# A hybrid decoder layer on eight cores: feed-forward with alternating taps, its first weights moved up, waits per tile; heads' inputs two pairs ahead, last copy by columns, squares paired

**Profile.** One profiled execution on the slowest core, in us unless ns is written; L12 is line 12 of the kernel. 1 busy time (PEld: TensorE's weight loads), 2 busy tenths in 40 slices (PEclk: granted clock), 3 DMA queues, 4 the chain that ended last, 5 costly groups with the idle time before them and its releaser, 6 DMA issues.

```text
span 1319.8 us, 20771 instructions; the slowest of 8 cores (1312.3 to 1319.8 us)
## 1 busy us (share of the span) xinstructions
PE 1008.6 (76%) x6004; PEld 504.9 (38%) x6004; DVE 910.8 (69%) x1427; ACT 659.4 (50%) x1318; POOL 326.5 (25%) x251
## 2 busy tenths in 40 slices
PE   3689999777787422323159986999999999789997
PEld 1355554344444211211013443554444444334443
DVE  3565789789887489788444994888888888822322
ACT  4686342677688445542453554655555555511111
POOL 1414454333300100000011002455545554400000
PEclk9999999689799856556579997999999999989999
DMA  8954232111112032034530653222222223132322
GB/s 244 280 166 120 78 97 76 48 49 49 49 57 73 17 50 54 11 64 112 148 93 1 239 208 129 111 97 97 96 97 96 96 103 115 40 112 96 124 100 96
DMA packets 46415, 131.65 MB, mean 100 GB/s; under 512 B 13832, under 2 KB 18312, under 8 KB 43088
## 3 DMA queue, kind: packets, MB, share of 16 engines
q1 hardware_dynamic: 45568, 127.96, 31.0%
q0 software_dynamic: 736, 2.36, 0.6%
HBM read 107.67 MB, written 20.99 MB: 97 GB/s over the span
## 4 chain that ended last, share of the span: by engine, by line
PE 37%; DVE 37%; issue 12%; DMA 6%; ACT 6%; DVEq 2%; SPq 1%; POOL 0%; ACTq 0%; POOLq 0%
PE psum L769 12%; DVE accg L1371 10%; DVE accv L1371 10%; PE psum L562 6%; PE psum L529 5%; DMA xt<-xw 3%; PE psum L727 3%; DVE mx L1041 2%; PE psum L759 2%; ACT pbf L804 1%; DMA gs<-Zp 1%; ACT hnb L783 1%; DVE hnb L993 1%; ACT hnT L797 1%; PE psum L518 1%
## 5 line engine op out<-in xcount | busy, mean ns | idle before, releaser
L759 PE MATMUL psum<-hn2T,wub 128*128 128x412 bf16 (+1 forms) x1760 | 336.4, 338 | 13.6 <-POOL wub L1444 9.7
L759 PEld LDWEIGHTS psum<-hn2T,wub 128*128 128x128 bf16 x1760 | 160.4, 97 | 189.5 <-issue 82.3
L1371 DVE SCALAR_TENSOR_TENSOR accg<-psum,cw_s,accg 128x410 f32<-128x410 f32 (+1 forms) x220 | 141.8, 645 | 46.3 <-DVE accv L1371 18.0
L1371 DVE SCALAR_TENSOR_TENSOR accv<-psum,cw_s,accv 128x410 f32<-128x410 f32 (+1 forms) x220 | 141.8, 645 | 32.6 <-DVE accg L1371 19.2
L769 PE MATMUL psum<-wdb,actT 128*128 128x512 bf16 x704 | 154.0, 382 | 12.6 <-POOL actT L1460 12.6
L1460 POOL TENSOR_TENSOR actT<-accg,accv 128x410 bf16<-128x410 f32 (+1 forms) x110 | 116.1, 1056 | 170.9 <-DVE accv L1371 163.7
L529 PE MATMUL psum<-winu,hnT 128*128 128x512 bf16 x512 | 131.1, 402 | 21.3 <-ACT hnT L797 19.6
L963 ACT ACTIVATE accg<-accg 128x410 f32<-128x410 f32 (+1 forms) x110 | 60.0, 545 | 146.2 <-DVE accg L1371 146.0
L769 PEld LDWEIGHTS psum<-wdb,actT 128*128 128x128 bf16 x704 | 69.3, 99 | 97.3 <-issue 15.5
L797 ACT ACTIVATE hnT<-psum 128x1024 bf16<-128x1024 bf16 x64 | 65.3, 1020 | 80.2 <-PE psum L518 80.2
L783 ACT ACTIVATE hnb<-xt 128x1024 bf16<-128x1024 f32 x64 | 68.1, 1064 | 35.9 <-DMA xt<-xw 35.8
(11 more groups left out here) (223 smaller groups left out, 1644.3 us busy)
## 6 DMA issues: line engine op xcount, KB each, us to landing
xt<-xw SPq DMA_DIRECT2D x64, 512.0 KB, 3.7
wus<-wup SPq DMA_DIRECT2D x22, 1024.0 KB, 5.8
wds<-wdown SPq DMA_DIRECT2D x22, 512.0 KB, 3.6
xr<-xo SPq DMA_DIRECT2D x16, 512.0 KB, 3.8
hs<-xr SPq DMA_DIRECT2D x16, 512.0 KB, 2.6
hr<-hs SPq DMA_DIRECT2D x16, 512.0 KB, 4.0
out<-ob SPq DMA_DIRECT2D x16, 512.0 KB, 2.9
wst<-win SPq DMA_DIRECT2D x15, 512.0 KB, 8.3
```

The lines of the kernel that those rows point to most:

```text
L759: ins = e.matmul(ps[(2 * k + gv) % 8][:, 0:n + 2], wub[fc % 2][:, dc, gv * 128:(gv + 1) * 128], hn2T[:, dc, t0:t0 + n + 2], start=(dc == 0 ...
L1371: e.scalar_tensor_tensor(a, ps[(2 * k + gv) % 8][:, 1 - i:n + 1 - i], cw3[:, ch, 1 - i:2 - i], a, ALU.mult, ALU.add).then_inc(*up("tap", ( ...
```

**Old kernel.**

| what | value |
|---|---|
| median of 3 runs | 1319.82 us (1318.36 to 1334.47) |
| the profiled execution | 1321.35 us |
| its span on the slowest core (core 3; the others 1312.3 to 1319.3) | 1319.8 us |
| PE busy | 1008.6 us, 76% |
| DVE busy | 910.8 us, 69% |
| ACT busy | 659.4 us, 50% |
| POOL busy | 326.5 us, 25% |
| mean granted TensorE clock of that core | 0.886 of full speed |
| transfers | 131.65 MB, 100 GB/s on average |

**Task.**

```python
hn = rms_norm(h, ln1_g)
q, k, v, u = split(hn @ w_in + b_in)            # 512, 128, 128, 512 columns
attn = sliding_window_gqa(rotary(q), rotary(k), v, sinks)      # window 128
y   = gelu(s5_ssm(u, ...))                      # 32 groups of 16 channels, 64 complex states each
ssm = y * sigmoid(y @ w_glu + b_glu)            # the gated unit
h = h + concat(rms_norm(attn, g_attn), rms_norm(ssm, g_ssm)) @ w_out
up = rms_norm(h, ln2_g) @ w_up                  # 2 x 2816 columns, gate and value
up = causal_depthwise_conv(up, conv_w, 3) + conv_b
h = h + (silu(gate) * val) @ w_down
out = rms_norm(h, lnf_g)
```

**Patch.**

- **Taps.** DVE's order within a step becomes gate tap 0, value tap 0, gate tap 1, value tap 1. The first two wait for their evacuation, the last two for the first tap of the same accumulator. The wait behind each last tap is gone.
- **First up-weights.** The first block gets buffers of its own (wus0, wub0) in the place of the last round's gelus. SP loads it behind the last read of the heads, POOL casts it behind the gated unit's last addition, before the end of stage D. PE computes feed-forward step 0 (`product_up(0)`) between the turns of tiles 14 and 15 (of 0 to 16) of the second norm. PE's wait for all names of stage D becomes a wait for three.
- **Waits per tile.** PE's wait for the end of stage E is gone. The down-projection takes banks 4 to 7 in place of 0 to 3, its first two tiles wait for the last taps on their banks, and each tile waits, ahead of its 22nd matmul, for the products of its own tokens. SP waits for the last up matmul alone before it loads what follows.
- **Heads' inputs.** PE's order in a round becomes: inputs 0, inputs 1, inputs 2, outputs 0, inputs 3, outputs 1, `earlier_inputs` of the next round, outputs 2, outputs 3.
- **Weights of the output projection.** SP asks for loads 0 to 5 before pair 12's store, 6 to 8 behind its read, 9 behind pair 13's. ACT casts 0 to 2 ahead of gelu 12 (2 behind the round's reduction), then 3 to 5, 6 and 7, 8, 9 behind gelus 12 to 15.
- **Last copy.** ACT copies columns 0 to 1023 and DVE columns 1024 to 2055, both on all 128 partitions. Behind it ACT runs a sigmoid on two elements; its name `sig` joins stage C's list.
- **Squares paired.** POOL adds the squares of two steps (`gsum`), and PE sums the pair in one f32 matmul: 10 instead of 20. Four buffers for squares instead of two. DVE's copy of a chunk's sums comes two steps later.

```diff
 # pe: heads
             inputs(4 * k)
+            inputs(4 * k + 1)
             for q in range(4 * k, 4 * k + 4):
-                if q % 4 < 3:
-                    inputs(q + 1)
-                elif k < 3:
+                if q % 4 < 2:
+                    inputs(q + 2)
+                elif q % 4 == 2 and k < 3:
                     earlier_inputs(k + 1)
                 outputs(q)
 # pe: gated unit
+        def square_sum(p):
+            c, m = divmod(p, 2)
+            e.wait_ge(*at("gsum", p))
             if m == 0 and c > 0:
                 e.wait_ge(*at("gms", c - 1))
+            e.matmul(ps[2][0:1, 0:8 * GC[c][1]], ones, sq2[2 * p % 4][:, 0:8 * GC[c][1]], start=(m == 0), stop=(m == 1)).then_inc(*up("gss", p))
-        for k in range(22):
+        for k in range(24):
             if k < 20:
                 glu(k)
-            if k >= 2:
-                square_sum(k - 2)
+            if k >= 4 and k % 2 == 0:
+                square_sum(k // 2 - 2)
 # pe: second norm and feed-forward
         for n in range(19):
             if n < 17:
                 oproj(n)
+            if n == 17:
+                e.wait_ge(*at("hn2T", 4))
+                product_up(0)
             if n >= 2:
                 turn_rows(n - 2)
-        for s in PH_D:
+        for s in ("gstd", "res", "hn2T"):
             e.wait_ge(*end(s))
+        for k in range(1, 5 * NFC):
+            product_up(k)
-        for s in PH_E:
-            e.wait_ge(*end(s))
         for n in range(16):
             for hf in range(2):
-                if n >= 2:
-                    e.wait_ge(*at("fin", (n - 2, hf)))
+                b = 4 + n % 2 * 2 + hf
+                e.wait_ge(*at("fin", (n - 2, hf)) if n >= 2 else at("tap", (5 * NFC - 4 + n, hf, 1)))
                 for f in range(NFC):
+                    if f == NFC - 1 and hf == 0:
+                        if n == 0:
+                            e.wait_ge(*at("wd", f))
+                        e.wait_ge(*at("act_out", 5 * f + (128 * n + 127) // 410))
 # act
+            if k == 3:
+                for i in range(3):
+                    gate_weights(i)
...
-                    for i in range(3 * (q - 12), min(10, 3 * (q - 12) + 3)):
+                    for i in ((3, 4, 5), (6, 7), (8,), (9,))[q - 12]:
                         gate_weights(i)
-        by_tokens(e, 3, 0, 96)
+        half_by_tokens()
+        e.activation(gs[0][:, 0:2], scalars, AF.Sigmoid).then_inc(*up("sig", "table"))
 # dve
+        def tap(k, gv, i):
...
+            e.wait_ge(*at("evac", (k, gv)) if i == 0 else at("tap", (k, gv, 0)))
+            e.scalar_tensor_tensor(a, ps[(2 * k + gv) % 8][:, 1 - i:n + 1 - i], cw3[:, ch, 1 - i:2 - i], a, ALU.mult, ALU.add).then_inc(*up("tap", (k, gv, i)))
+        for k in range(5 * NFC):
             for i in range(2):
+                for gv in range(2):
+                    tap(k, gv, i)
 # pool
             e.tensor_copy(mixS[:, m, 8 * j0:8 * (j0 + nb)], gs[k % 3][:, 0:8 * nb]).then_inc(*up("mix_s", k))
+            if k % 2:
+                e.wait_ge(*at("gsq", k))
+                a, b = (sq2[(k - 1 + i) % 4][:, 0:8 * nb] for i in range(2))
+                e.tensor_tensor(a, a, b, ALU.add).then_inc(*up("gsum", k // 2))
...
         weight_up(0)
+        for s in PH_D:
+            e.wait_ge(*end(s))
         weight_up(1)
 # sp
-        for i in range(3):
+        for i in range(6):
             gate_weights(i)
...
-            for i in range(3 * (q - 11), min(10, 3 * (q - 11) + 3)):
+            for i in ((6, 7, 8), (9,), (), ())[q - 12]:
                 gate_weights(i)
+        e.dma_start(out=wus0.rearrange("p c n -> p (c n)"), in_=wup_d[0]).then_inc(*up("wu_in", 0, 16))
         e.wait_ge(*at("w_out", 8))
```

More of the change, by code:

```diff
@@ L292, in build_program @@
     wglub = bf("wglub", 4 * 512).rearrange("p (c n) -> p c n", c=4)
-    sq2 = [f32("sq20", 416)]
+    sq2 = [f32(f"sq2{i}", 416) for i in range(2)]
     top[0] = R_T + 4096
     wstD.append(f32("wstD2", 1024))
-    sq2.append(f32("sq21", 416))
+    sq2 += [f32(f"sq2{i}", 416) for i in range(2, 4)]
+    assert top[0] <= R_T + 6144
     top[0] = R_K
@@ L741, in pe, with product_up @@
             e.matmul(ps[2][0:r, 420 + n:421 + n], srow[0:1, t0:t0 + r], ones[0:1], start=True, stop=True).then_inc(*up("gcol", n))
[L742 to L750 removed]
+        def product_up(k):
             fc, c = divmod(k, 5)
@@ L754, in pe @@
                 e.wait_ge(*at("wu", fc))
+            wgt = wub[fc % 2] if fc else wub0
             for gv in range(2):
@@ L879, in gate_weights, with half_by_tokens @@
                 e.activation(woutb[:, i - 2, :], wstD[i % 3], AF.Copy, scale=gmix[:, i - 2:i - 1]).then_inc(*up("w_out", i))
+        def half_by_tokens():
+            for i in range(4):
+                e.wait_ge(*at(f"y_in{i}", 12 + i))
+            e.activation(ybq[3][:, 0:1024].rearrange("p (j t) -> p j t", t=8), by_token(z3)[:, 0:128, :], AF.Copy).then_inc(*up("y_bf", "last"))
         tables(0)
@@ L1307, in dve @@
             y_out(4 * k + 3)
-        by_tokens(e, 3, 96, 128)
+        for i in range(4):
+            e.wait_ge(*at(f"y_in{i}", 12 + i))
+        e.tensor_copy(ybq[3][:, 1024:8 * NJ].rearrange("p (j t) -> p j t", t=8), by_token(z3)[:, 128:NJ, :]).then_inc(*up("y_bf1", "last"))
         for s in PH_C:
@@ L1327, in dve @@
             gated(k)
-            if k % 4 == 1 and k > 4:
+            if k % 4 == 3 and k > 4:
                 sums(k // 4 - 1)
@@ L1362, in dve @@
             e.wait_ge(*end(s))
-        def taps(k, gv):
+        def tap(k, gv, i):
             fc, c = divmod(k, 5)
@@ L1368, in taps @@
             a = (accg, accv)[gv][k % 3][:, 0:n]
-            e.wait_ge(*at("evac", (k, gv)))
+            e.wait_ge(*at("evac", (k, gv)) if i == 0 else at("tap", (k, gv, 0)))
+            e.scalar_tensor_tensor(a, ps[(2 * k + gv) % 8][:, 1 - i:n + 1 - i], cw3[:, ch, 1 - i:2 - i], a, ALU.mult, ALU.add).then_inc(*up("tap", (k, gv, i)))
+        for k in range(5 * NFC):
             for i in range(2):
-                e.scalar_tensor_tensor(a, ps[(2 * k + gv) % 8][:, 1 - i:n + 1 - i], cw3[:, ch, 1 - i:2 - i], a, ALU.mult, ALU.add).then_inc(*up("tap", (k, gv, i)))
-                e.wait_ge(*at("tap", (k, gv, i)))
-        for k in range(5 * NFC):
-            for gv in range(2):
-                taps(k, gv)
+                for gv in range(2):
+                    tap(k, gv, i)
         for s in PH_E:
@@ L1572, in sp @@
             e.dma_start(out=wds, in_=wd_v[:, fc, :]).then_inc(*up("wd_in", fc, 16))
-        for s in PH_E:
-            e.wait_ge(*end(s))
+        e.wait_ge(*end("up"))
         e.dma_start(out=lnf, in_=lnf_d).then_inc(*up("lnf_in", "all", 16))
```

63 lines of the change are left out of this document (30 added, 33 removed).

**Predicted.** DVE's taps were taken to bound the up-projection (3.13 us a step, PE 2.78). Terms -57, -16.4, -7 and +1.2 make -79 us: 1321.35 to 1242 for the profiled execution, 1240 us as median, range 1228 to 1259.

**Effect.** Faster: a run takes 6.1% less time than it did.

The changed kernel took **1243.74 us** (median of 4 runs, 1241.38 to 1246.01) against 1327.14 us for the kernel before in the same session; the ratio, from which runs with one half of the chip slowed are left out, is 0.939 (95% interval 0.931 to 0.947). Timed again in five rounds (the last experiment) it took 1242.88 us, ratio 0.9429 (0.9414 to 0.9443). Predicted were 1240 us, 1228 to 1259.

What follows compares the result with a forecast made beforehand.

Steps and rivals of the forecast that it cites:

- Feed-forward: Up- and down-projection: bound passes from DVE's taps to PE at 2.784 us a step, handovers shrink; 57 us less (50 to 59).
- The low clock at the start: Start of the feed-forward: 5 us at 1.2 GHz, losing 2.7 us.
- The first rival: Up-projection: DVE's distance does not shrink, taps stay at 3.13 us a step; 28 us less, 1269; chance 0.06.
- The second rival: Up-projection: accumulators bind, POOL's weight cast holds up a product in each of 22 blocks; 42 us lost, 1282; chance 0.05.
- The fourth: Feed-forward: PE, without a pause for 455 us, is granted 1.2 GHz for part of it; up to 1346; chance 0.02.
- Heads: Heads: PE issues inputs earlier, so DVE waits less for inputs and outputs; 16.4 us less (12 to 18).
- Heads' end: Transfers and copy after the heads: stores queue behind fewer loads, copy halves; 7 us less (2 to 11).
- the estimates for stores: Heads' end, SP's queue: a store takes 6 us behind three loads, 5 behind one, 3 behind none.
- The early table: Heads' end: loading the sigmoid table early brings almost nothing, since PE waits for it with all else of the stage.
- Gated unit: Gated unit: fewer column sums on PE, but POOL's addition excludes DVE's products; 1.2 us more (3.8 less to 7 more).
- last chain: End of the gated unit: POOL's addition of squares joins the final dependent chain, 1.1 us longer.
- the third rival: Heads' end transfers keep their time and the gated unit loses by POOL: 5 + 6 us more, 1251; chance 0.15.

Runs made afterwards that it cites:

- the last experiment: The changed kernel, unedited, timed again in five rounds beside the kernel before: 1242.88 us, ratio 0.9429.
- the first and third experiment: Changed kernel with the old tap order and waits: 1277.14 us; changed kernel with alternating taps, each waiting for the one ahead: 1289.98 us.
- the narrow addition: Changed kernel with GpSimd adding only the first 8 columns of each pair of squares instead of 408 or 416: 1238.71 us.
- the combined kernel: Changed kernel with bf16 squares summed singly in two banks, no POOL addition, and weight loads 6 to 9 behind the heads' last read: 1229.83 us.

**Why the prediction came out.**

**Feed-forward, right (457.4 against 458).** DVE's distance shrank as the earlier trace rows said, 0.56 us a tap, and PE became the bound at 2.78 us. The low clock at the start was charged with 2.7 us and cost 1.7: seven of eight cores have 3.4 us at the lower level behind the last normalised tile and take 457.4, the eighth has none and takes 455.7. The three pieces that experiments give back alone are 31.4 (taps), 9.9 (first weights) and 6.9 (wait for the stage), 48.2 of 57.3. The rest is no fourth part. With slow taps the handovers are worth more: the old taps in the changed kernel take 488.8, 25.9 less than before, where the handovers give 16.8 with fast taps. The wait for the stage explains most of the 9.1 between them, since PE stood still for 12.62 us before and for 4.38 with fast taps. The parts don't add.

The first rival, the distance stays, fell with the first and third experiment. The Trainium skill ("VectorE: DVE Perf Modes", The DRAIN you can't avoid) says, of eight copies, that a semaphore costs nothing extra between VectorE instructions; here the same taps in the same order stand 0.56 us apart without the chained waits and 0.82 with them, so for these taps it does not hold. The Trainium skill ("VectorE: DVE Perf Modes", Two Vector instructions with no wait between them) has instructions that need not wait for the end of the one ahead, and with that the overlap of 0.08 us agrees. The second rival fell too: ACT's evacuations waited for POOL's product three times, 1.7 us in all. The fourth, the low clock, fell: 0.99 and 1.00 over 457 us.

**Heads, right (17.0 against 16.4).** Waits for the inputs fell from 15.4 to 1.7 us, two at round starts, as worked out; waits for outputs fell by more than taken (from 4.3 us in the whole stage to 1.1).

**Heads' end, right in mechanism, too large (4.5 against 7).** The mis-sized terms are the estimates for stores: 7.33 us behind three loads where I took 6, 3.57 where I took 3, and the copy 2.19 in place of 1.85; 4.71 behind one load met the 5. That is 2 of the 2.5 us. Counted from the last skip term (medians over the cores), the last read is there 3.1 us earlier than before, where the prediction took 9 - 3.9 = 5.1, and the copy is 1.5 shorter where it took 1.8. Part of the loads' gain is used up by the faster heads: with the old order of inputs and the new loads the stretch is 21.6 us, 6.4 less than before, and of what the faster last round gains, 1.9 us are given back to the transfers. With the old loads about as much is given back: the last store is asked for 12.8 us behind the last skip term against 10.7 before. The early table brought nothing, as predicted, though only because the copy is by columns: with the copy by partitions it ends early, and the gate follows the copy after 2.21 us, against 3.40 before.

**Gated unit, right in sign, too small (2.4 against 1.2).** The groups of POOL and DVE (minimum, median, maximum in ns), to be read against the earlier trace rows; L1352 on z is the fourth product of each chunk:

```profile
L1467 POOL CAST mixS<-gs x20: 513/1141/1369, 648.6 to 682.0; 128x408 bf16<-128x408 f32 x12, 128x416 bf16<-128x416 f32 x8
...
L1352 DVE TENSOR_TENSOR gs<-gs,z x5: 882/1634/1702, 651.1 to 681.0; 128x408 f32<-128x408 f32 x3, 128x416 f32<-128x416 f32 x2
...
L1471 POOL TENSOR_TENSOR sq<-sq,sq x10: 1040/1051/1727, 651.3 to 682.7; 128x408 f32<-128x408 f32 x6, 128x416 f32<-128x416 f32 x4
```

The addition takes 1.05 us, as taken from the nearest row, and where it meets the fourth product, that one takes 1.63 us at the median in place of 0.9. Casts are longer too (1141 ns in place of 527), but that is not the loss: with the narrow addition they are as long, 1122 ns, in a stage of 33.4 us. The chunks follow at 7.05 us, before at 7.1. So they give nothing, as predicted, though the sum had 7.5.

The loss stands behind the last gate, the prediction's "last chain", which it put 1.1 us longer. The last gate starts 32.5 us behind the first, before 32.7; from there to the last copy of sums it is 6.6 us, before 4.0 (medians over the cores). Of these 2.6 us, 1.2 are the addition. The last product and its gate take 0.8 more: on six of eight cores that product starts 0.08 us behind the addition of the pair ahead and takes 1.69 us, on the other two it meets no addition and takes 0.88. The last sum takes 0.7 more, since on most cores it runs at the lower clock; on core 0, where the clock has fallen, and before:

```profile
683.88 1.52 PE L717 MATMUL psum<-sq,ones 128*1 128x408 f32 x2 [0.23 <-POOL sq L1471]
```

```profile
709.81 0.84 PE L709 MATMUL psum<-sq,ones 128*1 128x408 f32 x2 [0.40 <-ACT sq L916]
```

The Trainium skill ("SBUF — State Buffer", Who interferes with whom) says of the ports that VectorE and GpSimd share that whoever issues first has them for the whole instruction, and the other fully blocks; the durations agree within 0.2 us (0.96 us left of the addition and 0.88 of its own make 1.84 for the product, 1.69 were measured), and shortening the addition alone gave 5.7 us.

**Output projection, not foreseen.** Behind the paired sums PE's 34 matmuls of one column (L749) take 7.09 us in the profiled core; in that of the kernel with single squares 3.84:

```profile
686.22 7.09 PE L749 MATMUL psum<-ones,srow 1*8 1x1 f32 x34 [0.82 <-DVE srow L1357]
```

```profile
688.94 3.84 PE L749 MATMUL psum<-ones,srow 1*8 1x1 f32 x34 [0.82 <-DVE srow L1357]
```

These are the ends of a range: over the cores it is 4.96 to 7.10 us in the changed kernel, 3.84 to 5.38 with single squares and 3.84 to 6.17 before. From 686.0 to 700.0 the granted clock was 0.62, so most of it the lower level, after a gated unit in which PE was busy 27.5 us of 40.7 (35.7 of 40.4 in the kernel with single squares, where it was 0.88 behind it). The low clock falls just where 34 matmuls in a row stand on the path. None of it comes back behind them: in the changed kernel the four cores with 7.1 us take 88.9 to 90.0 us for the stage, the four with 5.0 take 87.3 or 87.4. So the +0.6 of the table depends on how many cores met it; the ten other profiles with paired sums, 89.2 to 89.9, make it some 2 us. That the pairing brings the low clock is read from these rows; what the clock alone does there was not tried apart.

Of the third rival, transfers that keep their time and a loss by POOL (1251), a third came true: 2.5 us at the heads' end and 1.2 in the gated unit, of 11.

**What to carry to other kernels.**

On VectorE look at the gap behind each instruction, and put an instruction that nothing holds between two that depend on each other, or just drop a wait on a result that the next instruction does not read; but only until another engine is the bound, since the rest of the speed is then free time. Before adding work to an idle GpSimd, count the VectorE instructions with two SBUF inputs that it will meet, at the end of the stage above all. When a stage becomes faster, follow its transfers: a load asked for ahead of a small store on the same queue is paid by whoever waits for the store.

**What the runs showed of the hardware beyond that.**

A VectorE instruction of 0.645 us that waits for the one ahead starts 0.10 us after its end with one wait and 0.17 with two; with none left open it starts 0.08 before its end. A store of two groups' gelus took 2.1 to 3.8 us from its issue to the read's with no load just ahead of it on the queue (all four stores and eight cores of the combined kernel); in the changed kernel it took 4.6 to 5.4 behind one load of 512 KB and 5.6 to 7.6 behind three. A sum over partitions of 408 columns in f32 took 0.85 us at the full clock and 1.52 at the lower level.
